# Norm of the last four tiles: root and scale on ScalarE, weight one tile later on VectorE, last bias in halves

### Which function is being tuned?

```python
y_x = merged @ w_o
x_new = layer_norm(DEEPNORM_ALPHA * x + gate_x * y_x, ln_g, ln_b)

def layer_norm(t, g, b):
    mu = mean(t); var = mean(square(t - mu))
    return (t - mu) * rsqrt(var + LN_EPS) * g + b
```

### What does the change do?

For tiles 12 to 15 ScalarE forms the reciprocal root as exp(-0.5 ln(var + eps)), scales the tile by it and makes the scaled mean; one table load stands ahead of them. VectorE subtracts the scaled mean and multiplies by the weight in one operation, one tile later than before. GpSimd adds the bias for tiles 12 to 14; VectorE adds that of tile 15 in two halves, each with a store of its own. One more constant is written at the start. Left out of the diff are four new semaphores, the raised counts of the constants in two waits, and `6 * m + 1` written as `yd(m, 1)` in one list.

```diff
@@ -374,15 +378,16 @@
         pool.affine_select(out=ident[:], in_=ident[:], pattern=[[-1, 128]], compare_op=ALU.not_equal, fill=1.0, base=0,
                            channel_multiplier=1).then_inc(s_pool_const, 1)
         pool.memset(consts[:, 0:1], RMS_EPS).then_inc(s_pool_const, 1)
+        pool.memset(consts[:, 1:2], LN_EPS).then_inc(s_pool_const, 1)
         pool.memset(consts[:, 2:3], -0.5).then_inc(s_pool_const, 1)
         pool.memset(ones_bf[:], 1.0).then_inc(s_pool_const, 1)
-        pool.wait_ge(s_pool_const, 6)
+        pool.wait_ge(s_pool_const, 7)
         for i in range(2):
             pool.memset(tab[i][64:128, 0:512], 1.0).then_inc(s_pool_const, 1)
-        pool.wait_ge(s_pool_const, 8)
+        pool.wait_ge(s_pool_const, 9)
         for i in range(2):
             pool.memset(tab[i][0:64, 1024:1536], 1.0).then_inc(s_pool_const, 1)
-        pool.wait_ge(s_pool_const, 10)
+        pool.wait_ge(s_pool_const, 11)
 
         def modulate(n, kc):
             u = x_use(n, kc // 4)
@@ -965,6 +970,11 @@
     mv = [sb("mv%d" % i, 202 * KB + 256 + 32 * i, [128, 4], F32) for i in range(4)]
     lng, xs2 = gate_bc, wst
 
+    def yd(t, step):
+
+
+        return 6 * t + step if t < 12 else 72 + 4 * (t - 12) + step
+
 
 
     USES, FIRST = [], {}
@@ -993,21 +1003,29 @@
             sp.dma_start(out=xs2[t][:], in_=x_d[t * 128:(t + 1) * 128, :]).then_inc(s_xs2[t], 16)
         for t in range(16):
             if t + 3 < 16:
-                sp.wait_ge(s_yd, 6 * t + 1)
+                sp.wait_ge(s_yd, yd(t, 1))
                 sp.dma_start(out=xs2[t % 3][:], in_=x_d[(t + 3) * 128:(t + 4) * 128, :]).then_inc(s_xs2[t % 3], 16)
-            sp.wait_ge(s_yp, 2 * t + 2)
-            sp.dma_start(out=out_d[t * 128:(t + 1) * 128, :], in_=rr[t % 4][:]).then_inc(s_out[t % 4], 16)
+            if t < 15:
+                sp.wait_ge(s_yp, 2 * t + 2 if t < 12 else 24 + t - 11)
+                sp.dma_start(out=out_d[t * 128:(t + 1) * 128, :], in_=rr[t % 4][:]).then_inc(s_out[t % 4], 16)
+        for hf in range(2):
+            sp.wait_ge(s_yz, 5 + hf)
+            sp.dma_start(out=out_d[15 * 128:16 * 128, hf * 512:(hf + 1) * 512],
+                         in_=rr[3][:, hf * 512:(hf + 1) * 512]).then_inc(s_out[3], 16)
         for s in range(4):
-            sp.wait_ge(s_out[s], 64)
+            sp.wait_ge(s_out[s], 64 if s < 3 else 80)
 
     def gpsimd_3():
         pool.wait_ge(s_lnc[1], 16)
-        for t in range(16):
+        for t in range(12):
             s = t % 4
             pool.wait_ge(s_yd, 6 * t + 5)
             pool.tensor_tensor(out=mv[s][:, 3:4], in0=mv[s][:, 2:3], in1=consts[:, 2:3], op=ALU.pow).then_inc(s_yp, 1)
             pool.wait_ge(s_ya, t + 1)
             pool.tensor_tensor(out=rr[s][:], in0=rr[s][:], in1=lnb[:], op=ALU.add).then_inc(s_yp, 1)
+        for t in range(12, 15):
+            pool.wait_ge(s_yz, t - 11)
+            pool.tensor_tensor(out=rr[t % 4][:], in0=rr[t % 4][:], in1=lnb[:], op=ALU.add).then_inc(s_yp, 1)
 
     def norm_tile(t):
         act.wait_ge(s_yp, 2 * t + 1)
@@ -1027,8 +1045,18 @@
                     act.activation(out=dst[m % 2][:], in_=gbank(m, t), func=AF.Sigmoid).then_inc(s_sig, 1)
                 if m % 2 == 0 and m >= 10:
                     norm_tile((m - 10) // 2)
-        for t in range(11, 16):
-            norm_tile(t)
+        norm_tile(11)
+
+        act.preload_act_table_set("natural_log_exp_and_others")
+        for t in range(12, 16):
+            s, k = t % 4, t - 12
+            act.wait_ge(s_yd, 72 + 4 * k + 4)
+            act.activation(out=mv[s][:, 2:3], in_=mv[s][:, 1:2], func=AF.Ln, bias=consts[:, 1:2]).then_inc(s_yln, 1)
+            act.wait_ge(s_yln, k + 1)
+            act.activation(out=mv[s][:, 3:4], in_=mv[s][:, 2:3], func=AF.Exp, scale=-0.5).then_inc(s_yrs, 1)
+            act.wait_ge(s_yrs, k + 1)
+            act.activation(out=rr[s][:], in_=rr[s][:], func=AF.Identity, scale=mv[s][:, 3:4]).then_inc(s_yn, 1)
+            act.activation(out=mv[s][:, 2:3], in_=mv[s][:, 0:1], func=AF.Identity, scale=mv[s][:, 3:4]).then_inc(s_yn, 1)
 
     def tensor_3():
         join_2(pe)
@@ -1066,6 +1094,13 @@
                                         rhs=wo_bf[:, kc, hf * 512:(hf + 1) * 512], start=(kc == 0), stop=(kc == 7))
                 ins.then_inc(s_ymm, 1)
 
+    def weight_last(t):
+
+        s = t % 4
+        dve.wait_ge(s_yn, 2 * (t - 12) + 2)
+        dve.scalar_tensor_tensor(out=rr[s][:], in0=rr[s][:], scalar=mv[s][:, 2:3], in1=lng[:], op0=ALU.subtract,
+                                 op1=ALU.mult).then_inc(s_yz, 1)
+
     def vector_3():
         join_2(dve)
         for what, m in UNITS:
@@ -1090,16 +1125,25 @@
                     dve.wait_ge(s_out[s], 16 * (m // 4))
                 dve.scalar_tensor_tensor(out=rr[s][:], in0=xs2[m % 3][:], scalar=ALPHA, in1=wtile(m)[:],
                                          op0=ALU.mult, op1=ALU.add).then_inc(s_yd, 1)
-                dve.wait_ge(s_yd, 6 * m + 1)
+                dve.wait_ge(s_yd, yd(m, 1))
                 for q in range(2):
                     dve.bn_stats(out=st6[s][:, q * 6:(q + 1) * 6],
                                  in_=rr[s][:, q * 512:(q + 1) * 512]).then_inc(s_yd, 1)
-                dve.wait_ge(s_yd, 6 * m + 3)
+                dve.wait_ge(s_yd, yd(m, 3))
                 dve.bn_aggr(out=mv[s][:, 0:2], in_=st6[s][:]).then_inc(s_yd, 1)
-                dve.wait_ge(s_yd, 6 * m + 4)
+                if m >= 12:
+                    if m > 12:
+                        weight_last(m - 1)
+                    continue
+                dve.wait_ge(s_yd, yd(m, 4))
                 dve.tensor_scalar_add(out=mv[s][:, 2:3], in0=mv[s][:, 1:2], scalar1=LN_EPS).then_inc(s_yd, 1)
                 dve.scalar_tensor_tensor(out=rr[s][:], in0=rr[s][:], scalar=mv[s][:, 0:1], in1=lng[:],
                                          op0=ALU.subtract, op1=ALU.mult).then_inc(s_yd, 1)
+        weight_last(15)
+        for hf in range(2):
+            dve.wait_ge(s_yz, 4)
+            cols = slice(hf * 512, (hf + 1) * 512)
+            dve.tensor_tensor(out=rr[3][:, cols], in0=rr[3][:, cols], in1=lnb[:, cols], op=ALU.add).then_inc(s_yz, 1)
 
     sync_3(), gpsimd_3(), scalar_3(), tensor_3(), vector_3()
     return nc
```

More of the change, by code:

```diff
@@ L154, in build_program @@
     s_yp = sem("y_by_pool")
+    s_yln = sem("last_logs_by_act")
+    s_yrs = sem("last_rstd_by_act")
+    s_yn = sem("last_scaled_by_act")
+    s_yz = sem("last_weighted_by_dve")
     s_out = [sem("stored%d" % i) for i in range(4)]
@@ L548, in sum_keys @@
             ring_free(key)
-            pe.wait_ge(s_pool_const, 6)
+            pe.wait_ge(s_pool_const, 7)
             pe.wait_ge(s_sq, sq_count(ci, 0))
@@ L682, in vector_0 @@
         odd_keys(0)
-        dve.wait_ge(s_pool_const, 10)
+        dve.wait_ge(s_pool_const, 11)
         rotary_terms(1)
@@ L975, in build_program @@
         else:
-            USES += [(s_yd, 6 * m + 1)] * 2
+            USES += [(s_yd, yd(m, 1))] * 2
     def gbank(m, t):
```

### What does the profiler show before the change?

The page is one execution under the profiler, slowest core; times in us unless marked ns, Lnnn a source line. Parts: engine busy times, 40 slices in busy tenths (PEclk is TensorE's granted clock), DMA queues, the critical chain, the costliest instruction groups (busy, mean ns, idle before and its releaser), DMA issues.

```text
span 777.5 us, 10536 instructions; the slowest of 8 cores (773.8 to 777.5 us)
## 1 busy us (share of the span) xinstructions
PE 710.2 (91%) x3147; PEld 284.9 (37%) x3147; DVE 409.9 (53%) x446; ACT 414.1 (53%) x514; POOL 154.4 (20%) x124
## 2 busy tenths in 40 slices
PE   3575887999999999999999999999999999999990
PEld 0131332333333333333344444444444444444440
DVE  0141775466566665465554536655335565655675
ACT  1143645999999999999964233212222132232311
POOL 1045420000000000000013323380002132232346
PEclk9997999999999999999999999999999999999995
DMA  8979550011111211100026664442100122211232
GB/s 248 342 218 287 168 159 1 14 42 43 47 40 49 68 42 48 42 14 21 14 96 244 242 234 172 157 143 76 60 1 32 78 82 82 82 68 68 82 109 108
DMA packets 23112, 80.16 MB, mean 103 GB/s; under 512 B 2833, under 2 KB 5393, under 8 KB 20882
## 3 DMA queue, kind: packets, MB, share of 16 engines
q1 hardware_dynamic: 23058, 79.48, 31.5%
HBM read 64.52 MB, written 8.39 MB: 94 GB/s over the span
## 4 chain that ended last, share of the span: by engine, by line
PE 83%; DMA 5%; POOL 3%; DVE 2%; issue 2%; ACT 2%; SPq 2%; DVEq 0%; ACTq 0%; POOLq 0%
PE pb L786 18%; PE pb L842 18%; PE pb L761 16%; PE pb L1046 14%; PE pb L1053 7%; PE pb L1065 5%; DMA xst<-x_t 5%; PE pb L525 2%; PE pb L584 2%; DVE kT L658 1%; POOL mv L1008 1%; POOL rr L1010 1%; ACT rr L1015 1%; POOL hxT L391 1%; SPq L310 1%
## 5 line engine op out<-in xcount | busy, mean ns | idle before, releaser
L746 ACT ACTIVATE pt<-pb 128x1024 bf16<-128x1024 f32 x288 | 264.1, 1356 | 6.7 <-PE pb L761 6.7
L761 PE MATMUL pb<-qT,kT 128*128 128x512 bf16 x576 | 170.5, 378 | 2.2 <-DVE qT L676 2.2
L786 PE MATMUL pb<-pt,Vaug 128*128 128x512 bf16 x576 | 170.4, 377 | 0.4 <-ACT pt L746 0.4
L799 DVE RECIPROCAL rden<-pb 64x512 f32<-64x512 f32 x32 | 107.4, 3355 | 93.6 <-PE pb L786 93.5
L842 PE MATMUL pb<-hxT,wbf 128*128 128x512 bf16 x640 | 138.5, 379 | 0.0
L1046 PE MATMUL pb<-hxT,wgt 128*128 128x512 bf16 x512 | 115.7, 379 | 1.9 <-DVE ycv L949 1.9
L842 PEld LDWEIGHTS pb<-hxT,wbf 128*128 128x128 bf16 x640 | 62.6, 98 | 75.8 <-issue 0.5
L761 PEld LDWEIGHTS pb<-qT,kT 128*128 128x128 bf16 x576 | 55.2, 96 | 71.2 <-issue 2.7
L786 PEld LDWEIGHTS pb<-pt,Vaug 128*128 128x128 bf16 x576 | 37.0, 96 | 103.7 <-issue 103.4
L1027 ACT ACTIVATE sgc<-pb 128x512 f32<-128x512 f32 x32 | 19.1, 597 | 104.2 <-PE pb L1046 103.4
L1046 PEld LDWEIGHTS pb<-hxT,wgt 128*128 128x128 bf16 x512 | 50.0, 98 | 62.5 <-issue 2.3
(11 more groups left out here) (94 smaller groups left out, 605.4 us busy)
## 6 DMA issues: line engine op xcount, KB each, us to landing
wst<-w_blk SPq DMA_DIRECT2D x40, 512.0 KB, 4.2
wa<-w_ada SPq DMA_DIRECT2D x8, 1024.0 KB, 16.9
xst<-x_t SPq DMA_DIRECT2D x8, 1024.0 KB, 11.1
wst<-x SPq DMA_DIRECT2D x16, 512.0 KB, 3.3
out<-rr SPq DMA_DIRECT2D x16, 512.0 KB, 2.6
wst<-w_ada SPq DMA_DIRECT2D x8, 512.0 KB, 4.1
rdsw<-rden SPq DMA_DIRECT2D x32, 128.0 KB, 2.2
wst<-w_o SPq DMA_DIRECT2D x8, 512.0 KB, 3.9
```

Of the source, the lines that this page charges most:

```text
L746: act.activation(out=pt[i % 4][:], in_=Sps[i % 3][:], func=AF.Exp, scale=SM_SCALE).then_inc(s_exp, 1)
L761: ins = pe.matmul(Sps[i % 3][:, j * 512:(j + 1) * 512], lhsT=kT[:, h, kt * 128:(kt + 1) * 128], rhs=qT[:, qc, h, :], start=True, stop=True)
L786: ins = pe.matmul(accp[:, hh * 512:(hh + 1) * 512], lhsT=Vaug[:, kt, vbase:vbase + 128], rhs=pt[i % 4][:, j * 512:(j + 1) * 512], start=(k ...
L799: dve.reciprocal(out=rden[r][drow, :], in_=acc[drow, :]).then_inc(s_ad, 1)
```

### How long did it take before?

| what | us |
|---|---|
| measured time, median of 3 (778.16 to 779.89) | 778.49 |
| time of the profiled execution | 778.52 |
| its span on the slowest core (cores: 773.8 to 777.5) | 777.5 |
| last run of output products on TensorE (tiles 11 to 15): start, length | 740.72, 17.43 |
| aggregate of tile 12 on VectorE: start, length | 751.59, 0.21 |
| scale of tile 11 on ScalarE: start, length | 749.52, 1.15 |
| power of tile 13 on GpSimd: start, length | 758.39, 1.53 |
| last GpSimd addition (tile 15): start, length | 771.89, 2.34 |
| table load on ScalarE, mean of one | 1.28 |

### Did it help?

Faster: a run takes 0.68% less time than it did.

The changed kernel takes 774.01 us (median of 6 runs, 773.16 to 774.41) against 778.70 us for the kernel before (median of 6). The ratio is 0.9932 with a 95% interval of 0.9921 to 0.9943: faster, by about 0.7%. The prediction was 774.0 us.

What follows compares the result with a forecast made beforehand. The norm's closing chain, not TensorE, was taken as the bound: three 4.3 us rounds from 751.8 reach 764.8, the last weight 768.3, the halves 769.8 against 774.23, 4.4 us less. Predicted 774.0 us, range 772.3 to 776.3.

Steps and rivals of the forecast that it cites:

- the loop through GpSimd: Closing part, before: GpSimd power 1.53, ScalarE scale 1.15 and GpSimd addition 2.34 follow one another, 5.28 us a tile; TensorE done earlier.
- VectorE would set the pace: Tiles 12 to 15: VectorE's 1.21, 1.29, 0.21 and 1.27, with gaps about 4.3 us a round; GpSimd keeps 2.34.
- the last weight would meet the addition of tile 14: End of closing part: weight of tile 15 meets that addition (764.9 to 767.2) and ends near 768.3.
- ScalarE's work for tile 15: End of closing part: three small operations of about 0.22 and one of 1.15, some 2.1 us, 763.4 to 765.6.
- The table load: ScalarE, behind tile 11's scale: delays little, as the weight of tile 12 is wanted only near 754.9.
- The halves were put at 0.69 each: Last bias, tile 15, on VectorE: two halves at 0.69 us each end at 769.8 against 774.23, 4.4 us less.
- The store behind them: After the last vector operation: the store still takes about 3.3 us.
- The way to a slower kernel: A tile's first VectorE operation is held by an addition; rounds grow over 2 us, time about 780; chance of slower 0.04.
- the power on GpSimd was priced at 1.53 us of work: Closing part, before: the GpSimd power counted as 1.53 us of a tile's 5.28.
- The small ScalarE operations on 128x1 tiles: ScalarE, tile 15: three small operations, taken at about 0.22 us each.

### Why was the prediction right?

The main cause: in the kernel before, VectorE's weight of a tile ran into GpSimd's bias addition of the tile before and was held until the addition was nearly 1.1 us past, and the next addition could not start until that weight, the power and the scale were done. This loop of engines waiting for one another cost 5.28 us a tile. The change takes the weight to the next tile, where the addition falls beside VectorE operations that are not held; this alone, with the last bias in halves, took a tile to 4.34 us. With the root on ScalarE too, which also takes the addition of the epsilon off VectorE, a tile costs 4.03 us, the length of VectorE's own work. The closing length (from the start of TensorE's last run of output products to the end of the last vector operation) fell from 33.51 to 28.22 us, and the time from 778.70 to 774.01 us.

What each part is worth, in closing length. With the last bias in two halves on VectorE in place, the later weight alone (and with it GpSimd's power ahead of the addition of the tile before) took it from 32.42 to 29.74 us, 2.68 less; the root on ScalarE alone took it to 30.59, 1.83 less; both gave 28.22, 4.20 less, 0.31 short of the sum. The halves took 1.09 or 1.10 whether the rest was done or not, and shorten the stretch behind the last vector operation as well: it is 2.4 to 2.8 us on the cores of the kernel with the halves alone, against 3.1 to 3.3 before. So the later weight is the largest part, but not the only one.

Step by step:

- That the closing part is bound by the loop through GpSimd and not by TensorE was right: TensorE runs the same 17.43 us, and every part that shortened the loop shortened the end.
- That VectorE would set the pace was right, at a round of 4.3 us, which was too long: 4.03 were measured. VectorE's four operations add up to 3.98 us, and some 0.3 was allowed for gaps. Two gaps of about 0.1 us are there, around the statistics, but the weight starts 0.12 us after the start of the aggregate (763.95, 764.07), which takes 0.21, and the next tile's first operation starts (761.24) as the weight still ends (761.32). Over three rounds the forecast was 0.8 us too long.
- That the last weight would meet the addition of tile 14, and be held by it, was right. It took 2.52 us instead of 1.27 and ended 1.08 after the addition, as forecast (1.1). ScalarE's work for tile 15, forecast at 2.1, took 764.25 to 766.27, 2.02 us. The table load, 752.05 to 753.33, let the first root start at 753.34, well before the weight that needs it at 756.03.
- The halves were put at 0.69 each; the two took 1.29 together, since they overlap a little. The store behind them was forecast unchanged at 3.3 us and the stretch took 2.7: the store of a half, 256 KB, landed 2.3 us after its issue, that of a whole tile, 512 KB, in the kernel before 2.9. These two terms and the round were mis-sized in the same direction: by the forecast, which had the last half end at 769.8, the closing part and the store would take 769.8 - 740.72 + 3.3 = 32.4 us, and they took 28.22 + 2.70 = 30.9.
- That the time nevertheless came to within 0.1 us of the forecast is partly luck: on the profiled core, the slowest of its execution, the closing part began 1.36 us later than before. Cores of one execution reach it more than 3 us apart, before and after, and the mean over the eight cores moved by only 0.34 us (739.25 to 739.59), so this is no effect that the runs tie to the change. Closing part and store together became 5.86 us shorter, the time 4.69.
- The way to a slower kernel, that the first VectorE operation of a tile (the sum with the residual) would be held by the additions too, did not come about: at 757.22 it took 1.21 us with an addition at 757.45 beside it. It reads one operand from PSUM; the weight that is held reads both its tensors from SBUF. The Trainium skill, page "SBUF — State Buffer", section "Who interferes with whom", says just that: a VectorE instruction with two SBUF inputs contends with a GpSimd instruction that reads SBUF, and one with at most one SBUF input does not, outside the two-port modes. The traces agree on both sides (1.21 us unheld, 2.52 against 1.27 held).

One reading in the prediction was wrong without hurting it: the power on GpSimd was priced at 1.53 us of work. With the weight moved away from it, a power took 0.55 us; beside a weight it took 1.51 and ended 0.41 after the weight. In the kernel before the same is seen: the weight of tile 11 ends at 748.96 and the power beside it at 749.36; the weight at 762.52, itself held, ends at 764.78, the power beside it at 765.19, and the scale starts only then:

```profile
747.91 1.45 POOL L1008 TENSOR_TENSOR mv<-mv,consts 128x1 f32<-128x1 f32 x1 [8.35 <-DVE mv L1100]
...
763.66 1.53 POOL L1008 TENSOR_TENSOR mv<-mv,consts 128x1 f32<-128x1 f32 x1
...
765.34 1.15 ACT L1015 ACTIVATE rr<-rr,mv 128x1024 f32<-128x1024 f32 x1 [4.12 <-POOL mv L1008]
```

So most of that 1.53 was GpSimd held by VectorE, in turn. This is why the root on ScalarE shortened a round with the weight at once by only 0.45 us (5.27 to 4.82): the rest of the weight, 1.09 us behind the addition, had to be waited for anyway. The unheld power is one power of one kernel, 0.55 or 0.56 us on each of the eight cores, and the scale that waits for it starts 0.09 us behind it, as behind a held one; no run was made for it alone. Once the weight comes one tile later, the root on ScalarE still gains 1.52 us (29.74 to 28.22). By the timelines 0.96 of it has come in by the first operation of tile 15 (761.95 - 741.83 against 761.24 - 742.08), 0.32 at each of tiles 13, 14 and 15, as VectorE no longer adds the epsilon, and the rest is the shorter way from tile 15's aggregate to its last weight.

### What carries over to other kernels?

Where two engines hand a buffer back and forth, look first for an operation of the one that runs into an operation of the other and is held by it: here moving one VectorE operation by one tile, so that it no longer overlapped a GpSimd addition (but for the last), took 2.68 us off the closing length, and taking the root off GpSimd alone 1.83. A duration that is longer beside another engine's operation is not the cost of the operation; find a row of it alone before it is used as a term. And when cores reach the last stage microseconds apart, measure a change in that stage from its own start, not by the time of the slowest core.

### What did the runs show of the hardware?

Holding goes both ways between VectorE and GpSimd. A weight that comes second ends 1.07 to 1.09 us after the addition it waited for, in the kernel before, in those with the weight at once or the power on GpSimd, and with the full change alike, and it then seems to take less than the 1.27 us that it takes alone. A power on a 128x1 tile that comes second ends 0.40 us or a little more after the weight. The Trainium skill, page "SBUF — State Buffer", section "SBUF: two separate sides", calls the shared port pair an exclusive lock that whichever operation starts first keeps for its whole instruction; the rows agree in both orders.

The small ScalarE operations on 128x1 tiles took 298 ns (logarithm, with a bias tile), 204 ns (exponential, scaled by a constant) and 281 ns (scale by a tile), where the prediction took 217 for each. The change of the table cost no more than its own 1.28 us: the scale before it ended at 752.03, the load ran from 752.05 to 753.33, and the logarithm started at 753.34.
